# Mixture loaded by halves of the tokens, output weights issued at the last query projection, output tiles begun at unit 8 of the last head pair

## The edit

The load of `mix` from device memory is split in two by tokens. The first 1024 tokens of row blocks 0 to 13 are loaded in head pair 6 after its value unit 15, once the last query projection is done; the rest in head pair 7 behind the load of row block 14. The issue of `wo[0]` on GpSimd moves from head pair 7 to head pair 6, ahead of two `gate_inverse` operations instead of behind them. The 30 matmuls of `pe_out2` begin at unit 8 instead of 10 and are spread over five places (8, 8, 6, 6 and 2) instead of four (8, 8, 8 and 6). Output tile 8 gains a wait for the second part.

```diff
--- before.py
+++ after.py
@@ -270,15 +270,15 @@
         for hp in range(8):
             if 1 <= hp < 5:
                 load_ring(RI["q", hp + 3])
-            if hp == 7:
-                e.wait_ge(*T.at("qproj", 31))
-                e.dma_start(out=wo[0][:], in_=wo_d[0]).then_inc(*T.dma("wo0", 0))
             if hp:
                 gate_inverse(e, hp - 1, 2)
                 gate_inverse(e, hp - 1, 3)
             if hp < 7:
                 for g in range(4):
                     copy_keys(e, hp + 1, g)
+            if hp == 6:
+                e.wait_ge(*T.at("qproj", 31))
+                e.dma_start(out=wo[0][:], in_=wo_d[0]).then_inc(*T.dma("wo0", 0))
             gate_inverse(e, hp, 0)
             gate_inverse(e, hp, 1)
         gate_inverse(e, 7, 2)
@@ -899,6 +899,8 @@
                 for g in range(4):
                     e.wait_ge(*T.at(f"mbst{g}", 6))
                 e.dma_start(out=mix[:, 14, :], in_=mix_s[14]).then_inc(*T.dma("mixl3", 14))
+                for c in range(14):
+                    sp_mix(e, c, 1, "mixl2")
             for g in range(4):
                 n = 4 * hp + g + 4
                 if n < 32:
@@ -906,13 +908,18 @@
                     sp_vc(e, n)
                 if g >= 2 and hp < 7:
                     sp_mx(e, hp, g - 2)
-            if hp == 6:
-                for c in range(8):
-                    e.dma_start(out=mix[:, c, :], in_=mix_s[c]).then_inc(*T.dma(f"mixl{c // 4}", c))
-                for g in range(4):
-                    e.wait_ge(*T.at(f"mbst{g}", 5))
-                for c in range(8, 14):
-                    e.dma_start(out=mix[:, c, :], in_=mix_s[c]).then_inc(*T.dma("mixl2", c))
+                if hp == 6 and g == 1:
+                    e.wait_ge(*T.at("qproj", 31))
+                    for c in range(8):
+                        sp_mix(e, c, 0, "mixl0")
+                    for h in range(4):
+                        e.wait_ge(*T.at(f"mbst{h}", 5))
+                    for c in range(8, 14):
+                        sp_mix(e, c, 0, "mixl1")
+
+    def sp_mix(e, c, t, name):
+
+        e.dma_start(out=mix[:, c, 1024 * t:1024 * t + 1024], in_=mix_s[c][:, 1024 * t:1024 * t + 1024]).then_inc(*T.dma(name, (c, t)))
 
 
 
@@ -1062,17 +1069,21 @@
     def tot_of(hp, g):
         return tot[(4 * hp + g) % 3]
 
+    OUT2 = (8, 10, 14, 18, 22)
+
     def pe_out2(e, k):
 
+        c0, c1 = ((0, 4), (4, 8), (8, 11), (11, 14), (14, 15))[k]
         if k == 0:
             e.wait_ge(*T.at("qb", 31))
             e.wait_ge(*T.at("wo0", 0))
-        if k < 3:
-            e.wait_ge(*T.at(f"mixl{k}", (3, 7, 13)[k]))
-        else:
+            e.wait_ge(*T.at("mixl0", (7, 0)))
+        if k == 2:
+            e.wait_ge(*T.at("mixl1", (13, 0)))
+        if k == 4:
             e.wait_ge(*T.at("mixl3", 14))
         for t in range(2):
-            for c in range(4 * k, min(4 * k + 4, 15)):
+            for c in range(c0, c1):
                 e.matmul(bank(6 + t), lhsT=mix[:, c, 128 * t:128 * t + 128], rhs=wo[0][:, c, :], start=(c == 0), stop=False)
 
     def pe_attn(e):
@@ -1082,8 +1093,8 @@
             if GAP[it]:
                 j, k = GAP[it]
                 pe_q(e, j, 8 * k, 8 * k + 8)
-            if it - 24 * 7 in (10, 14, 18, 22):
-                pe_out2(e, (it - 24 * 7 - 10) // 4)
+            if it - 24 * 7 in OUT2:
+                pe_out2(e, OUT2.index(it - 24 * 7))
             if it >= 2:
                 pe_values(e, it - 2)
             if it and GAP[it - 1] and GAP[it - 1][1]:
@@ -1183,6 +1194,8 @@
                     e.wait_ge(*T.at("mixb", (7, 3)))
                 m = e.matmul(bank((n + 6) % 8), lhsT=mix[:, 15, 128 * n:128 * n + 128], rhs=wo[0][:, 15, :], start=False, stop=True)
             else:
+                if n == 8:
+                    e.wait_ge(*T.at("mixl2", (13, 1)))
                 for c in range(16):
                     m = e.matmul(bank((n + 6) % 8), lhsT=mix[:, c, 128 * tt:128 * tt + 128], rhs=wo[cb][:, c, :],
                                  start=(c == 0), stop=(c == 15))
```

## The program it belongs to

```python
h = rms_norm(x)
z = h @ W_in          # conv value, GLU gate, conv gate | q | k | v | attention gate
y_a = pointwise(silu(layer_norm(depthwise_conv(a_val * sigmoid(a_glu))))) * silu(a_gate)
o   = mixture of three dilated-window attentions over (q, k, v)   # 16 heads of 64
y_b = o * silu(b_gate)
y   = concat([y_a, y_b], axis=-1) @ W_out                          # 2048 x 2048
return x + y
```

## Where the time went without the edit

| quantity | value |
|---|---|
| time of the slowest core, median of 2 runs | 1633.86 us (1633.55 to 1634.17) |
| profiled execution, its own time | 1636.62 us |
| profiled execution, span of core 3, the slowest | 1635.1 us |
| spans of the 8 cores | 1618.5 to 1635.1 us |
| TensorE matmul busy | 1548.5 us (95%) |
| VectorE, ScalarE, GpSimd busy | 625.3, 622.6, 280.4 us |
| granted TensorE clock, mean of a core | 0.984 to 0.994 |
| chain that ended last, by engine | PE 86%, DMA 4%, ACT 4%, DVE 2%, issue 2%, SPq 2% |
| first instruction of the last 64 output tiles' stage | 1406.6 us |

### One profiled run, no edit

How to read it: one execution, slowest core, us unless ns; L and a number is a source line. 1 busy time by engine, 2 the same in 40 slices (tenths; PEclk the granted TensorE clock), 3 DMA queues, 4 the chain that set the end, 5 groups by cost and what they waited for, 6 DMA issues and landing times.

```text
span 1635.1 us, 27908 instructions; the slowest of 8 cores (1618.5 to 1635.1 us)
## 1 busy us (share of the span) xinstructions
PE 1548.5 (95%) x10572; PEld 774.3 (47%) x10572; DVE 625.3 (38%) x859; ACT 622.6 (38%) x927; POOL 280.4 (17%) x180
## 2 busy tenths in 40 slices
PE   3999999999999999999999999999999985989999
PEld 0444444444445555555444444455555553434444
DVE  2413323414412333333540002468787875421211
ACT  2541543453231122222565312078888885300000
POOL 1012440342202323432000000011122221100000
PEclk9999999999999999999999999999999997989999
DMA  9782244234231532343367821154455448496554
GB/s 243 140 213 83 92 136 142 65 103 142 61 75 30 101 85 62 75 84 81 89 155 150 171 39 39 65 138 117 121 122 122 109 109 230 117 261 183 184 155 129
DMA packets 169377, 196.89 MB, mean 120 GB/s; under 512 B 112160, under 2 KB 132640, under 8 KB 163232
## 3 DMA queue, kind: packets, MB, share of 16 engines
q1 hardware_dynamic: 161328, 155.27, 32.0%
q0 software_dynamic: 7920, 39.85, 15.3%
HBM read 180.86 MB, written 54.07 MB: 144 GB/s over the span
## 4 chain that ended last, share of the span: by engine, by line
PE 86%; DMA 4%; ACT 4%; DVE 2%; issue 2%; SPq 2%; ACTq 0%; DVEq 0%
PE PP L604 14%; PE PP L445 14%; PE PP L638 14%; PE PP L425 13%; PE PP L1187 11%; PE PP L928 7%; PE PP L1034 4%; PE PP L686 3%; ACT pt L1102 3%; PE PP L998 3%; DMA xr<-xres 2%; PE PP L618 1%; DMA xp<-xT 1%; DMA mix<-mix_s 1%; DVE pt L1142 1%
## 5 line engine op out<-in xcount | busy, mean ns | idle before, releaser
L425 PE MATMUL PP<-hT,wk 128*128 128x512 bf16 x1024 | 234.9, 384 | 6.8 <-DVE hT L408 6.8
L604 PE MATMUL PP<-hT,ring 128*128 128x416 bf16 x1280 | 229.1, 339 | 0.0
L1102 ACT ACTIVATE pt<-PP 128x1024 bf16<-128x1024 f32 x192 | 188.2, 1018 | 93.5 <-PE PP L998 93.0
L445 PE MATMUL PP<-wv,hT 128*128 128x512 bf16 x1024 | 223.5, 379 | 0.0
L638 PE MATMUL PP<-hT,ring 128*128 128x512 bf16 x1024 | 221.5, 379 | 0.0
L1187 PE MATMUL PP<-wo,mix 128*128 128x512 bf16 x928 | 203.4, 383 | 7.5 <-DVE ot L1197 7.5
L604 PEld LDWEIGHTS PP<-hT,ring 128*128 128x128 bf16 x1280 | 125.1, 98 | 100.9
L425 PEld LDWEIGHTS PP<-hT,wk 128*128 128x128 bf16 x1024 | 100.8, 99 | 132.2 <-issue 14.0
L1142 DVE TENSOR_TENSOR pt<-pt,masks 128x1024 bf16<-128x1024 bf16 x192 | 138.5, 737 | 54.9 <-ACT pt L1102 54.5
L445 PEld LDWEIGHTS PP<-wv,hT 128*128 128x128 bf16 x1024 | 100.1, 98 | 122.9 <-issue 3.4
L638 PEld LDWEIGHTS PP<-hT,ring 128*128 128x128 bf16 x1024 | 100.2, 98 | 120.8
(11 more groups left out here) (92 smaller groups left out, 1499.2 us busy)
## 6 DMA issues: line engine op xcount, KB each, us to landing
xp<-xT SPq DMA_DIRECT2D x28, 1024.0 KB, 11.5
ring<-wsm POOLq DMA_DIRECT2D x40, 512.0 KB, 7.4
xr<-xres SPq DMA_DIRECT2D x64, 256.0 KB, 3.7
out<-ot SPq DMA_DIRECT2D x64, 256.0 KB, 2.3
kT_s<-kTo SPq DMA_DIRECT2D x16, 512.0 KB, 2.9
v_s<-vst SPq DMA_DIRECT2D x32, 256.0 KB, 3.0
kT<-kT_s SPq DMA_DIRECT2D x8, 1024.0 KB, 9.0
vcl<-v_s SPq DMA_DIRECT2D x32, 256.0 KB, 4.0
```

The costliest lines, as they stand in the source:

```text
L425: m = e.matmul(bank(KB[hp % 4]), lhsT=wk[hp][:, c, :], rhs=hT[:, c, (k % 4) * 512:(k % 4) * 512 + 512], start=(c == 0), stop=(c == 15))
L445: m = e.matmul(bank(6 + cb), lhsT=hT[:, c, t0:t0 + 128], rhs=wv[cb][:, c, :], start=(c == 0), stop=(c == 15))
L604: m = e.matmul(bank(b + n % 2)[:, 0:CH], lhsT=w[:, ck, :], rhs=hT[:, ck, CH * k:CH * k + CH], start=(ck == 0), stop=(ck == 15))
L1102: e.activation(out=pt[n % 3][:], in_=PP[n % 2][:], func=AF.Exp, scale=0.125).then_inc(*T.up("exp", n))
```

## Timing with the edit

The kernel now needs 0.7% less time.

The changed kernel takes 1626.24 us (median of 11 runs; the kernel before has 1636.59 in 10 runs beside it). The ratio is 0.993, with a 95% interval of 0.9917 to 0.9942: 11.5 us less (9.5 to 13.6). The profiled execution took 1625.47 us, with a span of 1623.9 us on core 3. The medians here take in some runs disturbed by a slower state; the ratio leaves them out.

A forecast was written before the change was run, and what follows sets the result against it. TensorE was taken to bound the kernel. Minus 11.3 us of mixture wait and 1.5 to 2 us of clock, with fillers about 0 and the residual wait kept at 7.5 us, sum to 13 us: 1621 us, range 1616 to 1630.

The forecast's parts named there:

- Where the wait was, and that it would go: Last head pair, first output filler: TensorE waits 11.3 us for the mixture, 11.1 at once; the change removes it.
- That it would vanish: At the output fillers: the mixture wait should vanish even with the filler a gap (about 4 us) forward, minus 11.3 us.
- 24 us of slack: Mixture load: first parts start about 13 us sooner, 3.7 MB saved are worth another 11, against a wait of 11.
- The 11 us: Mixture load: first parts are 3.7 MB instead of 7.3; the 3.7 MB saved are worth 11 us at 335 GB/s.
- 335 GB/s: Rate of the full DMA stretch before the change, used to price the 3.7 MB saved at 11 us.
- That the halving is worth something of its own: Mixture load: 3.7 MB less in the first parts gives 11 us, on top of the 13 us sooner start.
- The fillers: Last head pair: still 30 matmuls; one more gap is covered but the last holds only two, about 0.
- The clock: During the wait the clock fell to 0.50 for 2.9 us of matmuls; without the pause, minus 1.5 to 2 us.
- That the second parts pass unnoticed: Behind row block 14: 3.7 MB move roughly 1375 to 1393 us; tile 8 needs them some 30 us later.
- The rival: Output stage: second parts still moving, output tiles wait over 13 us more than 7.5, time 1637 us; no separate chance given.
- The total: Whole kernel: 13 us less, the same on all cores, so 1621 us.

## Afterwards

### Why the prediction was right, and what it mis-sized

**The main cause.** The kernel before left its DMA engines idle (a share of 0.02 for 6 us) just when the last query projection had freed the memory for the mixture and the output weights, and asked for both later, so that TensorE waited 11.3 us at the output fillers, 11.1 of them at the first. The changed kernel asks 11 us sooner for the weights and 13 us sooner for the mixture (12.8 and 14.6 us, counted from the last query matmul of core 3), and the wait is 1.4 us. With these two issues moved and nothing else changed, the kernel took 0.993 [0.9903, 0.9957] of the time before, the same as with the whole change (0.993 [0.9917, 0.9942]).

**Where the wait was, and that it would go: right.** Of 11.3 us, 9.9 went on the slowest core. Over the eight cores the stretch from the last query matmul to the output stage shrank by 12.8 us.

**That it would vanish: off by 1.4 us on the slowest core (by nothing to 2.9 us on the eight).** This is the step that was mis-sized. It set 24 us of slack, made of 13 us of earlier start and 11 us for 3.7 MB not sent, against a wait of 11 and a filler 4 us sooner. Counted from the last query matmul of core 3, the loads that the first filler waits for landed 12.7 us sooner, not 24, and the filler was ready 3 us sooner, not 4.

The 11 us came true only for the last of the fourteen row blocks: counted from the issue of the weights it landed after 42.8 us before and after 31.1 us in the changed kernel (means of the eight cores). The first filler does not wait for that one. Before, it waited for four whole row blocks, 2.1 MB; the change makes it wait for eight half row blocks, 2.1 MB again. These landed 27.6 us after the issue of the weights before and 26.2 us in the changed kernel. On core 3 hardly anything changed, 28 us from the issue of the weights to the first filler's start. Before:

```profile
1352.96 0.59 POOL L275 DMA_DIRECT2D wo<-wo  x1
...
1381.11 3.57 PE L1076 MATMUL PP<-wo,mix 128*128 128x512 bf16 x8 [11.07 <-DMA mix<-mix_s]
```

After:

```profile
1341.97 0.59 POOL L281 DMA_DIRECT2D wo<-wo  x1 [9.19 <-PE PP L935]
...
1370.21 1.89 PE L1087 MATMUL PP<-wo,mix 128*128 128x512 bf16 x8 [1.45 <-DMA mix<-mix_s]
```

Two runs say the same. With only the two issues moved, the filler waiting for four whole row blocks, its loads were there after 26.3 us; with only the halving, the filler waiting for four halves, 1.0 MB, after 23.3 us. The filler of the changed kernel reads only the first four of the eight blocks. The eight share one semaphore. Its count reached that of four loads at 1364.8 us on core 3, and the filler was ready at 1368.8; on the four cores that waited the count was 3.1 to 4.3 us ahead. The count does not say which loads make it up, so the fourth may have landed somewhat later. A wait for four blocks alone, on a semaphore of their own, might have removed the last 1.4 us; no run tried it.

The forecast also set no price on the weights. With the issue of the mixture alone moved, the first filler waited 0.6 to 4.1 us for the weights.

The rate was too high as well: 335 GB/s came from a stretch in which the weights had already landed. Dividing the bytes of each queue in the page by its share of the span gives 159 GB/s for the queue of GpSimd, which converts the weights on the way, and 297 GB/s for SyncE's. From these, an estimate for the weights and all fourteen row blocks is 38 us whole and 26 halved; on core 3 they took 42.2 and 32.0. At 335 GB/s the estimate would be 28 and 17.

The two transfers slow each other. The first four whole row blocks landed 21.4 us after their first issue in the kernel before, beside the weights, and 11.0 us after it where the weights alone had been moved early and were gone. The weights took 20.3 us where the mixture alone had been moved ahead of them, and 15.7 us where they ran before the mixture (means of the eight cores). The Trainium skill, DMA: Bandwidth & Descriptors, section Queues, rings and completion order, says that each DMA engine takes turns, packet by packet, between the queues that have work for it. The trace agrees in this, that both transfers lose by running together. So either one moved early helps both: moved alone, the weights shortened the stretch by 8.7 us and the mixture by 9.1, of the 11.6 that both gave.

**That the halving is worth something of its own: true alone, not on top.** Halves loaded at the old late place gave 2.9 us of time and 5.7 us of the stretch. With both issues early, halves instead of whole rows and fillers in five places instead of four shortened the stretch by only 1.2 us more, and no difference in time was measured (0.993 both). Halving the bytes and starting early are two ways out of the same jam. Whether the halves allow the sooner filler is not shown, as no run moved the filler without them.

**The fillers: about nothing forecast, little found.** The sooner filler hides one more accumulator read-out (idle time of 1.6 us there, 3.6 us with the fillers put back to their old places). With them put back the stretch was 0.7 us longer and the kernel took 0.9952 [0.9937, 0.9968] of the time before, against 0.993 [0.9917, 0.9942]; the intervals overlap, so a gain in time is possible and not shown.

**The clock: 1.5 to 2 us forecast, 2.2 measured.** The granted clock had been 0.50, 1.2 GHz, in the 8 us from 1376 in which TensorE stood still and then began again. Without the pause, all stretches of core 3 from 1358 to 1430 show 1.00, and the matmuls of the stretch are busy 43.06 us instead of 45.27. One half-clocked piece stays, 0.62 from 1346 to 1352 and 0.81 in the next 6 us, at the same units as before.

**That the second parts pass unnoticed: right.** They were issued from 1379.6 to 1387.9 us, no output tile waited for them, and the wait for the residual tiles is 7.5 us in both kernels. The rival, that they push that wait up by more than 13 us, did not come. (Its price was off in itself: 13 us on top of the forecast of 1621 is 1634; the 1637 given for it takes 16.)

**The total: 13 us forecast, 11.5 measured (9.5 to 13.6).** The forecast of 1621 us stood on a time before of 1633.86; ten runs put that at 1636.59, which is 2.7 of the 5.2 us between 1621 and 1626.24. Another 1.5 are the gain that fell short, and the last 1.0 lies between the two medians, 10.3 us apart, and the 11.5 of the ratio.

### What to carry to other kernels

When an engine waits for a load, read the DMA share of the stretch before the load's issue. If it is near zero and the buffer is already free, move the issue there, and look at every transfer that shares the engines, for any of them moved may free all the others. Reckon what a cut in bytes gains at the load that the first consumer waits for: here the cut halved each row block, but the consumer was made to wait for twice as many. For how long the whole takes to land, the rate of each queue (its megabytes over its share of the span) came nearer than the best stretch of the trace, and was still 4 to 6 us short. Compare two executions from the last point at which their programs are alike, not from the start of the span.

### What the runs showed of the hardware

- **The later core of a pair pays in the output stage.** Cores 0 and 1, 2 and 3, 4 and 5, 6 and 7 behave as pairs. In the changed kernel the four cores that reached the output stage first (1388.3 to 1390.4 us) took 217.8 to 218.1 us from there to the end, and their partners, which came 4 to 6 us behind, 227.7 to 228.1. The partner's extra 10 us are mostly the 7 to 8 us wait for residual tiles and the half-clocked matmuls behind it. In the kernel before, cores 4 and 5 came within 0.1 us of each other and took 225.0 and 224.6 us. The slowest core of the changed kernel is thus a second comer. The Trainium skill, HBM Reference, section Specifications (TRN2), has the two cores of a memory domain share its bandwidth, which fits the pairs; no run here took one core of a pair away, so the cause is not shown.
- **Issuing a load can hold its engine for long.** A single issue of a 256 KB load held SyncE for 8.7 us in the changed kernel, and one of 512 KB for 14.5 us with only the mixture early, in both cases with the weights and other mixture loads under way; what SyncE issues behind it comes later by as much. With only the weights early, when they had landed before the first mixture load was issued, no mixture issue on any core took over 1.8 us. With the weights put back late in the changed kernel, when the first halves were issued by 1.4 us after them at the latest, none of these issues took over 1.3 us.
- **A pause without a releaser.** In the same few microseconds in which the transfers fill the DMA engines (a share of 0.93 and 1.00 from 1344 to 1350 us), cores 4 and 5 of the changed kernel stood still for 2.4 and 2.9 us before the values of one unit; it was 3.4 us on a core with only the issues moved and 3.7 us on one with the fillers put back. The waits name a mask product, but that of this unit had long been done. About 1 us of it is the wait for an accumulator read-out, which core 3 of the kernel before has at the same place; the read-out had ended 1.1 to 2.5 us before TensorE went on, and for that part the trace shows nothing. A packet of the instruction queue falls into the same stretch, but also on core 0 of the changed kernel, which does not pause so. What it waited for is open.
